# Matrix engine's chain program written out over its stages; low-rank products, affine operation and chain rows moved

## The diff under test

TensorE's program no longer uses the loop: all twenty iterations are written out. The other engines keep the loop and get one more iteration ahead of it. `waited` is gone. The two low-rank products of decay and a are made for the pair after next, behind the Gram products, into other banks; the gate's follow them, and ScalarE's work on them moves with them. The affine operation of the finish goes from the first to the fourth stage, the k rows from the fifth to the fourth. The load of the low-rank weights goes ahead of the store of the state. The diff leaves out the eighteen removed calls of `waited()`.

```diff
-        sout_ready stk_ready trans_bk_mm var_mm var_ready gnroot scaled affine out_ready wkv_stored tile_gate pool_gate""".split()
+        sout_ready stk_ready trans_bk_mm var_mm var_ready gnroot scaled affine out_ready wkv_stored pool_gate act_gate""".split()
...
+    FIRST_STAGE = -2
     LV = 5
...
+        iteration(FIRST_STAGE, 0, operands=False, inverse=False, chain=False, finish=False)
         iteration(-1, 1, inverse=False, chain=False, finish=False)
...
             def pair_io(p, i, weights=True, states=True):
-                sp.wait_ge(fin_ready, p)
-                sp.dma_start(wkv_out[p - 1].rearrange("p (b n) -> p b n", b=9), SOUT).then_inc(wkv_stored, 16)
                 if weights:
                     sp.wait_ge(gg_ready, p + 1)
                     sp.dma_start(L2[i], L2_all[p + 2]).then_inc(l2_loaded[i], 16)
+                sp.wait_ge(fin_ready, p)
+                sp.dma_start(wkv_out[p - 1].rearrange("p (b n) -> p b n", b=9), SOUT).then_inc(wkv_stored, 16)
                 if states:
...
             run("r", HHI1, HLO1)
-            def waited():
-
-                pe.sem_inc(tile_gate, 1)
             def heads(out, weights, moving, start=True, stop=True):
...
             def iteration(t, par, operands=True, inverse=True, chain=True, finish=True):
                 n, m, j = t + 1, 1 - par, t - 1
+                gates = not isinstance(t, int) or t + 2 < PAIRS
...
                         early_products(s_)
                     if operands and s_ == 0:
-                        if later(n):
-                            pe.wait_ge(gg_ready, n)
+                        if chain and later(j):
+                            pe.wait_ge(var_ready, j)
+                        elif not chain:
+                            pe.wait_ge(kp_ready, n + 1)
                         pe.wait_ge(kksq_ready, n + 1)
...
                     if chain:
                         late_products(s_)
-                    if operands and s_ == 1:
-                        pe.wait_ge(kkroot, n + 1)
-                        pe.wait_ge(l2_loaded[m], by_parity(n, m))
-                        mm_(bank[7][:, 0:TOK], L2[m][:, 0:128], hidden[:, 0, :], start=True, stop=True).then_inc(z_mm, 1)
-                    if operands and s_ == 2:
-                        pe.wait_ge(gates_ready, n + 1)
-                        mm_(bank[7][:, 0:TOK], L2[m][:, 128:256], hidden[:, 1, :], start=True, stop=True).then_inc(lora_mm, 1)
                     if inverse:
...
                     head_sums(bank[5], TB).then_inc(bonus_mm, 1)
+                wide = lambda dst, l2, at, i, start=True, stop=True: mm_(dst[:, 0:TOK], l2[:, at:at + 128], hidden[:, i, :],
+                                                                       start=start, stop=stop)
+                if gates:
+                    pe.wait_ge(l2_loaded[par], by_parity(n + 1, par))
+                    if operands:
+                        pe.wait_ge(kkroot, n + 1)
+                    wide(bank[6], L2[par], 0, 0).then_inc(z_mm, 1)
+                    wide(bank[7], L2[par], 128, 1).then_inc(lora_mm, 1)
+                if operands:
+                    wide(bank[1], L2[m], 256, 2, stop=False)
+                    wide(bank[1], L2[m], 384, 3, start=False).then_inc(gate_mm, 1)
                 if chain:
-                    pe.wait_ge(*((kp_ready, n + 1) if operands else (gg_ready, PAIRS)))
+                    if gates:
+                        pe.wait_ge(kp_ready, n + 2)
                     pe.wait_ge(y_ready, j + 1)
...
                     turned(bank[2], X[m][:, 1, :, :].rearrange("p c t -> p (c t)")).then_inc(x2_mm, 1)
                 if chain:
+                    if operands:
+                        pe.wait_ge(gg_ready, n + 1)
                     pe.wait_ge(sax_ready, j + 1)
...
                     pe.wait_ge(bonus_ready, n + 1)
...
+                    if gates:
+                        pe.wait_ge(gates_ready, n + 2)
                     turned(bank[5], BR)
                     turned(bank[6], KR).then_inc(trans_bk_mm, 1)
-                    pe.wait_ge(*((var_ready, j + 1) if chain else (kp_ready, n + 1)))
-                    mm_(bank[7][:, 0:TOK], L2[m][:, 256:384], hidden[:, 2, :], start=True, stop=False)
-                    mm_(bank[7][:, 0:TOK], L2[m][:, 384:512], hidden[:, 3, :], start=False, stop=True).then_inc(gate_mm, 1)
...
             pe.wait_ge(a_free, G["o"] - 2)
             pe.wait_ge(b_free, G["o"] - 2)
-            pipeline(iteration, pe.Fori)
+            for t in range(FIRST_STAGE, PAIRS + 2):
+                iteration(t, t % 2, operands=-1 <= t < PAIRS - 1, inverse=0 <= t < PAIRS, chain=1 <= t <= PAIRS, finish=t >= 2)
             run("o", HHI1, HLO1, (h_ready, H_BEFORE["o"]))
...
                 n, m, j = t + 1, 1 - par_, t - 1
+                gates = not isinstance(t, int) or t + 2 < PAIRS
...
                         x_evac(s_, 0)
                         x_evac(s_, 1)
-                    if finish and s_ == 0:
+                    if finish and s_ == 3:
                         act.wait_ge(scaled, t - 1)
...
                         act.wait_ge(kksum_mm, n + 1)
                         activation(TC[:, 0:TOK], bank[7][:, 0:TOK], ACT.Sqrt).then_inc(kkroot, 1)
-                    if operands and s_ == 1:
-
-                        act.wait_ge(z_mm, n + 1)
-                        steps.done(activation(DEC[:, 0:TOK], bank[7][:, 0:TOK], ACT.Tanh, bias=w0_half[:, ds(n)], scale=0.5))
-                        steps.wait()
-                        activation(DEC[:, 0:TOK], DEC[:, 0:TOK], ACT.Exp, scale=0.5 * DECAY_SCALE, bias=decay_bias)\
-                            .then_inc(gates_ready, 1)
-                    if operands and s_ == 2:
-
-                        act.wait_ge(lora_mm, n + 1)
-                        steps.done(activation(TA[:, 0:TOK], bank[7][:, 0:TOK], ACT.Tanh, bias=a0_half[:, ds(n)], scale=0.5))
-                        steps.wait()
-                        activation(KP[:, 0:TOK], TA[:, 0:TOK], ACT.Identity, scale=ka_half[:, ds(n)], bias=ka_rest[:, ds(n)])\
-                            .then_inc(kp_ready, 1)
                     if chain and s_ == CHUNKS - 1:
-                        if finish:
-                            act.wait_ge(out_ready, t - 1)
+                        act.wait_ge(*((at_ready, t + 1) if inverse else (out_ready, t - 2)))
                         act.wait_ge(y_mm, j + 1)
                         activation(YY[m], bank[0][:, 0:TOK], ACT.Copy).then_inc(y_ready, 1)
+                if gates:
+
+                    act.wait_ge(z_mm, n + 2)
+                    steps.done(activation(DEC[:, 0:TOK], bank[6][:, 0:TOK], ACT.Tanh, bias=w0_half[:, ds(n + 1)], scale=0.5))
+                    steps.wait()
+                    activation(DEC[:, 0:TOK], DEC[:, 0:TOK], ACT.Exp, scale=0.5 * DECAY_SCALE, bias=decay_bias)\
+                        .then_inc(gates_ready, 1)
+                    act.wait_ge(lora_mm, n + 2)
+                    if operands:
+                        act.wait_ge(rkk_ready, n + 1)
+                    steps.done(activation(TA[:, 0:TOK], bank[7][:, 0:TOK], ACT.Tanh, bias=a0_half[:, ds(n + 1)], scale=0.5))
+                    steps.wait()
+                    activation(KP[:, 0:TOK], TA[:, 0:TOK], ACT.Identity, scale=ka_half[:, ds(n + 1)], bias=ka_rest[:, ds(n + 1)])\
+                        .then_inc(kp_ready, 1)
                 if operands:
+                    act.wait_ge(gate_mm, n + 1)
+                    act.sem_inc(act_gate, 1)
+                    activation(k_all[:, n, :], bank[1][:, 0:TOK], ACT.Copy).then_inc(gg_ready, 1)
                     act.wait_ge(x2_mm, n + 1)
...
                     activation(SD, SD, ACT.Sqrt).then_inc(gnroot, 1)
                 if operands:
-                    act.wait_ge(gate_mm, n + 1)
                     act.wait_ge(trans_bk_mm, n + 1)
...
                         ins = activation(TK[m][i], bank[5 + i][:, 0:PADTOK].rearrange("p (c t) -> p c t", c=CHUNKS), ACT.Copy)
                     ins.then_inc(tok_act, 1)
-                    activation(k_all[:, n, :], bank[7][:, 0:TOK], ACT.Copy).then_inc(gg_ready, 1)
...
                     stt(TB[:, T], r_all[:, n, :], par("rk", n), KP[:, T], ALU.mult, ALU.mult).then_inc(rkk_ready, 1)
-                steps_n = {1: norms, 2: decays, 3: b_rows, 4: k_rows}
+                def rows():
+                    b_rows()
+                    k_rows()
+
+                steps_n = {1: norms, 2: decays, 3: rows}
                 for s_ in range(LV):
                     def t1(z):
                         cs = level_chunks(s_, z)
```

More of the change, by code:

```diff
@@ L309, in build @@
      sout_ready, stk_ready, trans_bk_mm, var_mm, var_ready, gnroot, scaled, affine, out_ready, wkv_stored,
-     tile_gate, pool_gate) = [sem(n) for n in RSEMS]
+     pool_gate, act_gate) = [sem(n) for n in RSEMS]
     xset_ready = [sem(f"xset_ready{z}") for z in range(2)]
     s0_loaded = [sem(f"s0_loaded{i}") for i in range(2)]
+    FIRST_STAGE = -2
     LV = 5
```

(1 more changed line is left out.)

## What the kernel has to compute

```python
D_MODEL, HEAD_SIZE, N_HEADS = 2048, 64, 32
def rwkv_mixer(h, shift_prev, S0, v_first, p, j):
    ...
    r = xr @ p['rwkv_wr'][j]
    k = xk @ p['rwkv_wk'][j]
    v = xv @ p['rwkv_wv'][j]
    wlog = -jax.nn.softplus(-(p['rwkv_w0'][j] + jnp.tanh(xw @ p['rwkv_w1'][j]) @ p['rwkv_w2'][j]).astype(f32)) - 0.5
    decay = jnp.exp(-jnp.exp(wlog))
    ...
    a = jax.nn.sigmoid(p['rwkv_a0'][j] + (xa @ p['rwkv_a1'][j]) @ p['rwkv_a2'][j])
    g = jax.nn.sigmoid(xg @ p['rwkv_g1'][j]) @ p['rwkv_g2'][j]
    kk = heads(k * p['rwkv_kk'][j])
    kk = kk / jnp.maximum(jnp.sqrt(jnp.sum(kk * kk, axis=-1, keepdims=True)), 1e-12)
    k = k * (1.0 + (a - 1.0) * p['rwkv_ka'][j])
    rh, kh, vh, ah = heads(r), heads(k), heads(v), heads(a)
    S, y = wkv7_scan(S0.astype(f32), rh, heads(decay), kh, vh, -kk, kk * ah)
    mean = jnp.mean(y, axis=-1, keepdims=True)
    var = jnp.mean(jnp.square(y - mean), axis=-1, keepdims=True)
    yn = ((y - mean) * lax.rsqrt(var + GN_EPS)).reshape(B, T, D)
    yn = yn * p['rwkv_lnw'][j].astype(f32) + p['rwkv_lnb'][j].astype(f32)
    bonus = jnp.sum(rh * kh * p['rwkv_rk'][j].astype(f32), axis=-1, keepdims=True) * vh
    out = ((yn + bonus.reshape(B, T, D)).astype(h.dtype) * g) @ p['rwkv_wo'][j]
```

## Baseline

| | |
|---|---|
| median of 3 runs | 2944.91 us (2943.74 to 2949.14) |
| the profiled execution, its own time | 2936.58 us |
| its span | 2934.8 us |
| TensorE busy | 2683.1 us (91%) |
| VectorE busy | 1642.7 us (56%) |
| ScalarE busy | 1352.4 us (46%) |
| GpSimd busy | 428.3 us (15%) |
| 1475 to 1775 us: TensorE, VectorE, ScalarE busy | 241.79, 162.46, 120.99 of 300 us |
| the same stretch: granted clock, DMA share | 0.91, 0.07 |

### Profiler output for the unedited kernel

How to read it: one execution, slowest core, us unless ns; L and a number is a source line. 1 busy time by engine, 2 the same in 40 slices (tenths; PEclk the granted TensorE clock), 3 DMA queues, 4 the chain that set the end, 5 groups by cost and what they waited for, 6 DMA issues and landing times.

```text
span 2934.8 us, 69044 instructions
## 1 busy us (share of the span) xinstructions
PE 2683.1 (91%) x25416; PEld 2580.2 (88%) x25416; DVE 1642.7 (56%) x2457; ACT 1352.4 (46%) x2301; POOL 428.3 (15%) x806
## 2 busy tenths in 40 slices
PE   3899999999999699997887778779899999999997
PEld 2799999999999699997666666669899999999997
DVE  7665545654564777335555555634656546654654
ACT  1577435553453455333443444433577435543552
POOL 3221001110112200000111111112112001100112
PEclk7899999999999899999999999989999999999999
DMA  3444444444444444441000000024455444444444
GB/s 114 156 162 152 165 158 157 150 164 157 157 152 144 152 146 168 156 163 69 14 25 25 25 25 25 25 85 165 140 161 168 168 160 163 164 165 165 164 144 142
DMA packets 113726, 378.37 MB, mean 129 GB/s; under 512 B 12080, under 2 KB 22960, under 8 KB 113328
## 3 DMA queue, kind: packets, MB, share of 16 engines
q1 hardware_dynamic: 113584, 376.26, 38.2%
HBM read 363.61 MB, written 12.60 MB: 128 GB/s over the span
## 4 chain that ended last, share of the span: by engine, by line
PE 87%; DVE 7%; ACT 3%; issue 3%; POOL 0%; DMA 0%; DVEq 0%; ACTq 0%; POOLq 0%
PE bank L542 24%; PE bank L544 24%; PE bank L543 24%; PE bank L654 11%; PE bank L620 1%; DVE ysd L1289 1%; DVE pext L1358 1%; ACT L1012 1%; DVE tb L1266 1%; PE bank L794 0%; PE bank L853 0%; DVE ar L1296 0%; PE bank L797 0%; PE bank L604 0%; DVE rnorm L1148 0%
## 5 line engine op out<-in xcount | busy, mean ns | idle before, releaser
L1141 DVE TENSOR_TENSOR wlo<-raw,whi 128x1024 fp32r<-128x1024 f32 (+1 forms) x672 | 794.5, 1197 | 776.7 <-ACT whi L875 775.8
L542 PE MATMUL bank<-h_hi,whi 128*128 128x290 f32 (+1 forms) x3520 | 1059.3, 301 | 45.2 <-DVE h_lo L1167 38.1
L875 ACT ACTIVATE whi<-raw 128x1024 fp32r<-128x1024 f32 (+1 forms) x672 | 685.3, 1032 | 836.5 <-PE bank L544 815.2
L544 PE MATMUL bank<-h_hi,wlo 128*128 128x290 f32 (+1 forms) x3520 | 1056.8, 300 | 0.0
L543 PE MATMUL bank<-h_lo,whi 128*128 128x290 f32 (+1 forms) x3520 | 1056.0, 300 | 0.0
L542 PEld LDWEIGHTS bank<-h_hi,whi 128*128 128x128 f32 x3520 | 668.2, 190 | 49.7 <-issue 44.2
L543 PEld LDWEIGHTS bank<-h_lo,whi 128*128 128x128 f32 x3520 | 668.7, 190 | 0.0
L544 PEld LDWEIGHTS bank<-h_hi,wlo 128*128 128x128 f32 x3520 | 668.5, 190 | 0.0
L542 PE MATMUL bank<-act_hi,whi 128*128 128x304 f32 (+1 forms) x1376 | 410.1, 298 | 1.1 <-DVE act_lo L1226 1.1
L544 PE MATMUL bank<-act_hi,wlo 128*128 128x304 f32 (+1 forms) x1376 | 410.4, 298 | 0.0
L543 PE MATMUL bank<-act_lo,whi 128*128 128x304 f32 (+1 forms) x1376 | 409.7, 298 | 0.0
(11 more groups left out here) (209 smaller groups left out, 3024.9 us busy)
## 6 DMA issues: line engine op xcount, KB each, us to landing
raw<-W_all SPq DMA_DIRECT2D x648, 512.0 KB, 3.3
raw<-W_all SPq DMA_DIRECT2D x32, 192.0 KB, 3.1
wkv_out<-sout SPq DMA_DIRECT2D x16, 288.0 KB, 2.2
l<-L_all SPq DMA_DIRECT2D x16, 256.0 KB, 2.8
s<-wkv_st SPq DMA_DIRECT2D x16, 256.0 KB, 3.0
x<-xT SPq DMA_DIRECT2D x4, 608.0 KB, 6.1
x_spill<-x SPq DMA_DIRECT2D x1, 2432.0 KB, 7.2
x<-x_spill SPq DMA_DIRECT2D x1, 2432.0 KB, 9.4
```

The source lines that it names most:

```text
L542: mm_(acc, wh, xh, start=first, stop=False)
L544: return mm_(acc, wl, xh, start=False, stop=last)
L875: activation(WHI[q][:, 0:n], RAW[q][:, 0:n], ACT.Copy).then_inc(whi_ready, 1)
L1141: tt(WLO[q][:, 0:n], RAW[q][:, 0:n], WHI[q][:, 0:n].bitcast(f32), ALU.subtract).then_inc(wlo_ready, 1)
```

## Forecast, written ahead of the run

No engine was full; a chain alternating between engines set the time of the head-pair iterations. 2944.9 - 22 (loop) - 30 (moved work) + 3 (first stage) = 2896 us, shaded to 2898 us, range 2876 to 2924 us.

## Timing with the edit

About level: a run takes 0.43% less time than it did.

| | before | after |
|---|---|---|
| median | 2944.91 us (2940.13 to 2949.14, 7 runs) | 2932.16 us (2930.81 to 2934.26, 7 runs) |
| ratio to before | | 0.9957, 95% interval 0.9945 to 0.9968 |
| span of the profiled execution | 2934.8 us | 2931.2 us |
| 1440 to 1880 us: TensorE busy, granted clock | 353.99 of 440 us, 0.92 | 340.33 of 440 us, 0.91 |
| twelve iterations, from the first to the thirteenth reciprocal of ysd | 450.1 us | 450.3 us |

The kernel is 12.75 us faster, and the forecast was 47 us. Between the two profiled executions, the twelve steady iterations take the same time. What is gained there lies at the end: the three intervals of that reciprocal behind them sum to 68.7 us, where they were 75.6 us. The two traces are not the two medians: the profiled execution of the kernel before took 2936.58 us, 8 us less than its median, and that of the kernel after 2933.0 us.

A forecast was written before the change was run, and what follows sets the result against it.

The forecast's parts named there:

- moved work: Second and third stages of the head-pair iterations: shorter waits for rhs, net 2 us an iteration, 30 us for 15 iterations.
- new first stage: The first stage that the change newly adds: claimed to cost about 3 us.
- "Faster": Whole kernel: faster by over 0.2%, chance 0.93; within 0.2% 0.03, slower by over 0.2% 0.04.
- written-out loop: TensorE's loop jumps: 3.7 us a pass, six passes, about 22 us back if other engines' loops don't fill the gap.
- The stages: The four stages up to ar: waits for rhs shrink, VectorE's reciprocals then bound, ar comes about 3.7 us earlier.
- "Two products (1.4 us) come in there, and the mean sum waits some 0.3 us for kp": Behind the Gram products: low-rank products and a wait for kp give back part of the 3.7 us, leaving net 2 us.
- strongest way to the other side: Costs behind Gram products exceed gains by 3 us in 15 iterations, another loop fills the gap: 2990 us; slower 0.04.

## Looking back

### Why the prediction was right in direction and wrong in size

The main cause: the moved low-rank work put a table load of ScalarE, 1.28 us, on the path behind the Gram products. TensorE waited 2.1 us for it in 13 iterations (for kp, ScalarE's last result behind the load), and its clock fell to half behind that wait. The moved work was forecast to give 27 us net (30 us, less 3 us for the new first stage) and gave nothing: written out, the kernel took 2930.8 us without it and 2932.2 us with it. With the load taken early it took 2904.7 us, 26.1 us less than without the moved work, nearly what had been forecast. (An early load was not tried in a kernel without the moved work.) The second cause is smaller: writing out alone gave 11.4 us instead of 22 us. Together these are the 34 us by which 2932.2 us missed the forecast of 2898 us, within some 3 us.

TensorE's half clock was also there before the change. With TensorE's waits filled by matmuls of no use, the written-out kernel without the moved work went from 2930.8 to 2905.1 us, and the one with it and the early load from 2904.7 to 2881.1 us. So these 24 to 26 us are not a cost of the moved work; only the second dip of each iteration was, and it went with the early load. (The filled kernels lose part of y's sum, so they are measurements and not versions.)

**"Faster" was right.** The kernel takes 2932.2 us and took 2944.9 us. But the way there was not the one forecast: the gain is about that of the written-out loop alone (11.4 us), and the moved work, from which most was expected, gave none of it.

**The written-out loop, forecast at 22 us from 3.7 us a pass, gave 11.4 us.** This was measured alone: 2930.8 us against 2942.1 us. The forecast priced a jump at its pause of 2.4 us and a slower start of 1.2 us behind it, six times. The trace of the kernel before has five such pauses, 2.4 to 2.8 us and 13.4 us in all, and they did go. The failed step is that the iteration without a jump, 34.4 us, was held for the normal one, to which all would come. It was one of the four quickest of twelve: at a granted clock of 1.00 it took 34.4 us, the next one, with a jump, 40.9 us at 0.87, and the mean was 37.5 us. Written out, the mean was 36.9 us, since the half clock came back without any jump near it. With matmuls of no use in TensorE's waits, the written-out kernel went to 34 to 35 us an iteration and 2905.1 us, at a mean clock of 1.00 from 1440 to 1880 us instead of 0.91. "Part 1: The HAM clock gate" in TensorE: Matmul & The Clock Gate of the Trainium skill names the same two states, 1.2 and 2.4 GHz, and says that activity releases the lower one. The trace agrees: stretches at 0.50 of the clock stand behind waits, and with the waits filled the mean is 1.00.

**The stages, from an iteration's first chunk state to the moment when ar is ready, were forecast to give 3.7 us an iteration and gave 2.7 us** (21.05 us before, 18.35 us after). ScalarE's waits did go: TensorE waited 50.7 us for rhs before and 0.9 us after. VectorE bounds the stages, as forecast: TensorE now waits 55.8 us for its t. The missing 1 us is mostly VectorE's own: with the affine operation later and the k rows sooner, its last operations fell on GpSimd's. In the kernel after (timeline)

```profile
1602.54 0.69 DVE L1291 TENSOR_TENSOR ar<-nkk,ppt 128x303 f32<-128x303 f32 x1
...
1602.86 1.38 POOL L1543 TENSOR_TENSOR sax<-sa,con 128x576 f32<-128x576 f32 x1
1603.16 1.42 DVE L1292 TENSOR_TENSOR ar<-r_all,ppt 128x304 f32<-128x304 f32 x1
```

the two ar operations take 0.69 and 1.42 us; in the kernel before they took 0.47 us each, but tb, which lay beside sax there, took 1.45 us and now 1.10 us. That is 0.8 us more in all.

**"Two products (1.4 us) come in there, and the mean sum waits some 0.3 us for kp" was the step that failed most.** This was the price put on what the moved work gives back behind the Gram products, 1.7 us an iteration; measured between two iterations, it was 5.9 us. The wait was 2.1 us. A wait of 0.3 us has no room for a table load of 1.28 us, and the forecast has no term for one at that place. The load ran behind ScalarE's wait for the product: ScalarE sat idle for 6.25 us, then loaded for 1.28 us. One early tanh of one column moved the load, and 27.5 us of 2932.2 us went. "What ACT_TABLE_LOAD costs" in ScalarE: Activation LUTs of the Trainium skill gives about 1283 ns for the load, and the trace has 1.28 us. The same section of the Trainium skill adds a drain and comes to 2.66 us for a switch of tables. Here a switch took 1.3 us: in the kernel before an operation ended at 1595.12 us, the load ran from 1595.14 us and the function behind it began at 1596.43 us. There were two loads in an iteration before and after, so the place of the load decided and not the count.

**The clock was no term of the sum.** The base was an iteration at full clock, and against it the clock cost as much as any term. Behind the wait for ar the Gram products took 4.1 us instead of 2.6 us, and behind the wait for kp the final products of SAX and VX 3.3 us instead of 2.1 us, at a granted clock of 0.72 in both 6 us stretches. Together that is about 2.8 us in each iteration, where a net gain of 2 us had been forecast. That loss did not come on top of the average iteration before, though: from 1440 to 1880 us the mean clock was 0.92 of full before and 0.91 after.

**The new first stage, forecast to cost about 3 us,** was not tried by itself. In the traces the first reciprocal of ysd comes 2.1 us later than before (1436.79 us, was 1434.70 us), which fits.

**The strongest way to the other side** (2990 us) was that the moved work would cost behind the Gram products all that the stages give and 3 us more, and that another engine's loop would take over the jump's gap. The first half happened against the 34.4 us iteration, 5.9 us for a gain of 2.7 us, the second not: every steady iteration takes 37.5 us, whether the other engines jump in it or not. Of the moved parts, the affine operation and the k rows were no loss (2922.1 us with both, written out, and 2930.8 us without), and the low-rank products, with the removed increments and the new first stage, cost 10 us (2932.2 us). The increments were not tried by themselves.

**In the twelve steady iterations the gains and losses cancelled in the two traces**: 450.1 us before and 450.3 us after. The gain that the traces show came in the last iterations, 68.7 us instead of 75.6 us, where there are no low-rank products of decay and a left to make. The trace before is of an execution 8 us quicker than its median, so part of the 12.75 us is in neither.

### What to carry to other kernels

When work moves from one stage to another, look at what the engine's first instruction there needs: a table load stands with the first function that uses it, and a one-column call of that function earlier takes it off the path. On a chain that alternates between engines, read the granted clock in stretches of 2 to 6 us and price each wait of TensorE with the half clock behind it; here 1 to 2 us of waiting cost as much again. And before one iteration of a loop is taken as the price of all, list several periods in a row with their granted clock: only four of twelve took 34.2 to 34.4 us, and the mean was 37.5 us.

### What was not expected of the hardware

- The dips of the clock follow the pattern of waits more than any single wait. In the kernel before, an iteration with 1.92 us of waiting ahead of the Gram products ran them at full clock in 1.37 us, and the changed kernel, with 1.64 us, ran them in 2.40 us.
- Added work made the kernel faster: the filled written-out kernel has 391.87 us of TensorE busy in 440 us and takes 2905.1 us, the unfilled one 363.07 us and 2930.8 us.
- The price of a jump is not fixed. TensorE's pause was 2.4 to 2.8 us in one loop body and 3.1 to 3.6 us in another with the same matmuls in another order. Writing out gave 11.4 us in the one and, with the increments removed too, 43.8 us in the other.
- The same VectorE operation of 304 columns (ar from r) took 0.47 us alone and 1.42 us beside a GpSimd operation of 576 columns.
